# Time-step preparation of an SSD mixer made token-major and moved into the projection before it, with a fourth buffer for broadcast rows

**Profiler page.** How to read it: one execution, slowest core, us unless ns; L and a number is a source line. 1 busy time by engine, 2 the same in 40 slices (tenths; PEclk the granted TensorE clock), 3 DMA queues, 4 the chain that set the end, 5 groups by cost and what they waited for, 6 DMA issues and landing times.

```text
span 2400.5 us, 35971 instructions
## 1 busy us (share of the span) xinstructions
PE 2136.8 (89%) x14406; PEld 1948.2 (81%) x14406; DVE 1231.3 (51%) x1765; ACT 905.5 (38%) x1370; POOL 172.5 (7%) x248
## 2 busy tenths in 40 slices
PE   7998889799999997998688799897599999999990
PEld 5776667699999997998466689896499999999990
DVE  1334541433223325676578857423466666766674
ACT  0033420412112114333235445212456565666654
POOL 2011210000000000000132400000200000000001
PEclk9999999899999998999688999897799999999995
DMA  4236662923123210222245422113467776777765
GB/s 142 71 99 200 211 197 59 399 79 107 53 78 88 73 53 21 85 88 70 77 146 155 145 89 71 63 44 106 167 221 260 236 262 231 232 247 251 251 226 170
DMA packets 295885, 349.31 MB, mean 146 GB/s; under 512 B 10951, under 2 KB 249815, under 8 KB 295723
## 3 DMA queue, kind: packets, MB, share of 16 engines
q1 hardware_dynamic: 282502, 299.67, 39.8%
q0 software_dynamic: 12768, 47.49, 5.3%
q10 hardware_dynamic: 504, 0.60, 0.1%
HBM read 299.87 MB, written 47.85 MB: 145 GB/s over the span
## 4 chain that ended last, share of the span: by engine, by line
PE 81%; DVE 7%; DMA 4%; ACT 4%; issue 2%; POOL 1%; SPq 0%; POOLq 0%; DVEq 0%; ACTq 0%
PE ps L1120 18%; PE ps L1393 9%; PE ps L1137 9%; PE ps L1302 8%; PE ps L1409 8%; PE ps L847 7%; PE ps L1395 6%; PE ps L1051 3%; DMA ring<-cs_rows 2%; PE ps L1396 1%; PE ps L866 1%; PE ps L861 1%; PE ps L1205 1%; PE ps L948 1%; ACT xT L1468 1%
## 5 line engine op out<-in xcount | busy, mean ns | idle before, releaser
L1393 PE MATMUL ps<-xgs,blk_hi 128*128 128x384 f32 x1232 | 245.8, 338 | 2.8 <-DVE xgs L2444 2.8
L2106 DVE TENSOR_TENSOR fw_l<-ring,fw_h 128x1024 fp32r<-128x1024 f32 (+1 forms) x60 | 79.7, 1331 | 286.1 <-ACT fw_h L1607 286.1
L1393 PEld LDWEIGHTS ps<-xgs,blk_hi 128*128 128x128 f32 x1232 | 220.9, 189 | 3.5 <-issue 3.0
L1607 ACT ACTIVATE fw_h<-ring 128x1024 fp32r<-128x1024 f32 (+1 forms) x60 | 68.7, 1149 | 389.4 <-PE ps L1120 334.2
L2439 DVE TENSOR_TENSOR blk_lo<-arena,blk_hi 128x2048 fp32r<-128x2048 f32 (+1 forms) x98 | 197.5, 2023 | 17.6 <-ACT blk_hi L1790 17.6
L1395 PEld LDWEIGHTS ps<-xgs,blk_lo 128*128 128x128 f32 x1408 | 182.5, 192 | 0.0
L1395 PE MATMUL ps<-xgs,blk_lo 128*128 128x192 f32 x1408 | 182.4, 271 | 0.0
L847 PE MATMUL ps<-xT,ring 128*128 128x288 f32 (+1 forms) x672 | 169.6, 416 | 9.2 <-issue 6.5
L1790 ACT ACTIVATE blk_hi<-arena 128x2048 fp32r<-128x2048 f32 (+1 forms) x98 | 165.8, 1704 | 30.7 <-DMA arena<-in_moe_w 30.6
L847 PEld LDWEIGHTS ps<-xT,ring 128*128 128x128 f32 (+1 forms) x672 | 127.3, 190 | 50.2 <-issue 10.0
L1409 PE MATMUL ps<-blk_hi,hs 128*128 128x512 f32 x528 | 150.7, 394 | 0.0
(11 more groups left out here) (472 smaller groups left out, 4008.5 us busy)
## 6 DMA issues: line engine op xcount, KB each, us to landing
arena<-in_moe_w SPq DMA_DIRECT2D x76, 1024.0 KB, 5.4
ring<-in_moe_w SPq DMA_DIRECT2D x50, 1024.0 KB, 5.3
ring<-in_ssd_w_in SPq DMA_DIRECT2D x48, 512.0 KB, 4.6
ring<-in_ffn_w SPq DMA_DIRECT2D x44, 512.0 KB, 5.2
ring<-in_cache_k SPq DMA_DIRECT2D x64, 256.0 KB, 2.9
arena<-in_cache_v SPq DMA_DIRECT2D x48, 256.0 KB, 2.9
arena<-in_moe_w SPq DMA_DIRECT2D x24, 512.0 KB, 4.0
sorted_x<-ring POOLq DMA_DIRECT2D x1, 10752.0 KB, 33.2
```

Of the source, the lines that this page charges most:

```text
L1393: mmul(o[:, 0:2 * CAP], wh[:, k, :], xgs[:, k, :, :].rearrange("p u n -> p (u n)"), start=(k == 0), stop=False)
L1607: f(fw_h[:, n % RAW, 0:K, :], ring[:, m % RAW, 0:K, (n % 2) * P:(n % 2 + 1) * P], ACT.Copy).then_inc(w_hi, 1)
L2106: tt(fw_l[:, n % RAW, 0:K, :], ring[:, m % RAW, 0:K, (n % 2) * P:(n % 2 + 1) * P], fw_h[:, n % RAW, 0:K, :].bitcast(F32), ALU.subtract).th ...
```

**Timings so far.**

| what | us |
|---|---|
| median of 3 runs (lowest, highest) | 2400.26 (2399.02, 2408.41) |
| profiled execution: its own time, span | 2402.28, 2400.5 |
| PE busy | 2136.8 (89%) |
| DVE busy | 1231.3 (51%) |
| ACT busy | 905.5 (38%) |
| POOL busy | 172.5 (7%) |

**Reference program.**

```python
proj = x @ w_in                      # z (2048), xBC (4096), dt (32 heads)
xbc = silu(causal_conv(xbc))
dt = softplus(dt + dt_bias); A = -exp(a_log)
cs = cumsum(dt * A, over the 128 tokens of a chunk)      # sample: over 8 tokens
y  = ((C B^T) * exp(cs_l - cs_s) * causal * dt_s) @ x        # within a chunk
st = B^T (exp(cs_end - cs) * dt * x); h = exp(cs_end) * h + st   # across chunks
y += C h * exp(cs) + d_skip * x
```

**Modification.**

1. The dt columns are loaded first of the projection's weights, multiplied token-major (tokens on the partitions, 32 heads in the columns) right behind the layer norm's output k by k, in bank 7, with the bias as a product of `ones` and a row. Softplus then works on 128x160 instead of 32x576.
2. Its steps are placed into the projection's loop on ACT and DVE: at n=0 (Exp), n=1 (Ln on ACT, eight steps on DVE), n=11 and n=12 (XU - SLOTS - 1 and XU - SLOTS).
3. The cumulated sums are products with masks, done by PE between unit 11 and unit 12 in banks 0 to 2; PE then waits for `cs_ok`, until ACT has copied them out. `run_row`, the scan and the 128 broadcast products fall away; the decays of the sample sequences need two products (`ds_mm`).
4. The rows cs and exp(cs) are stored to DRAM within the projection; row loads begin when the last unit is done.
5. `eb` and `ex` get a fourth buffer, and SP loads a tile's rows one tile earlier. The fourth buffer lies where the second z unit was loaded, which now comes after the chunked part.
6. ACT and POOL no longer wait for the transposed arrays; DVE waits for the last `conv_silu` and begins `pre_x(0, 0)`.

```diff
+            pe.wait_ge(loaded[C_DT % SLOTS], 32 * (C_XBC // SLOTS + 1))
+            mmul(ps[:, 7, 0:5 * SH], ones[0:1, :], dt_row[:].rearrange("p c h -> p (c h)"), start=True, stop=False, skip_group_check=True)
+            for k in range(KD):
+                pe.wait_ge(ln_out, KD + k + 1)
+                for c, (m, c0) in enumerate(CHUNKS):
+                    for r in ((0,) if m == P else (0, NS)):
+                        last = mmul(ps[r:r + m, 7, c * SH:(c + 1) * SH], xT[:, k, c0:c0 + m], ring[:, C_DT % SLOTS, k, 0:SH],
+                                    start=False, stop=(k == KD - 1), skip_group_check=True)
+            last.then_inc(pe_step.sem, 1)
...
+            pe.wait_ge(free["xb"], XU - SLOTS + 1)
+            pe.wait_ge(dve_step.sem, dve_step["dt_ok"])
+            mmul(ps[:, 0, 0:NC], sl_mask[:], l_tok[:, 0:NC], start=True, stop=True)
+            for r in (0, NS):
+                mmul(ps[r:r + NS, 0, NC:NC + SH], seq_mask[:], l_tok[0:NS, NC:NC + SH], start=True, stop=True)
+            mmul(ps[:, 0, 160:160 + NC], ones[:], l_tok[:, 0:NC], start=True, stop=True)
+            for r in (0, NS):
+                mmul(ps[r:r + NS, 0, 160 + NC:160 + NC + SH], seq_full[:], l_tok[0:NS, NC:NC + SH], start=True, stop=True)
+            for c in range(NCH):
+                mmul(ps[0:SH, 1, c * P:(c + 1) * P], l_tok[:, c * SH:(c + 1) * SH], sl_mask[:], start=True, stop=True)
+            mmul(ps[0:SH, 2, 0:NS], l_tok[0:NS, NC:NC + SH], seq_mask[:], start=True, stop=True).then_inc(pe_step.sem, 1)
+            pe.wait_ge(act_step.sem, act_step["cs_ok"])
+            for j in range(SLOTS):
+                xb_unit(XU - SLOTS + j, j)
...
+                if n == 0:
+                    act.wait_ge(dve_step.sem, dve_step["dt_a"])
+                    f(dt_t[2], dt_t[1], ACT.Exp, scale=-1.0)
+                    f(a_row[:], a_row[:], ACT.Exp).then_inc(act_step.sem, 1)
+                if n == 1:
+                    act.wait_ge(dve_step.sem, dve_step["dt_u"])
+                    f(dt_t[1], dt_t[3], ACT.Ln).then_inc(act_step.sem, 1)
+                if n == XU - SLOTS - 1:
+                    act.wait_ge(pe_step.sem, pe_step["tk_mm"])
+                    f(tok[:, 1, :], ps[:, 0, 0:160], ACT.Copy)
+                    f(total, ps[:, 0, 160:320], ACT.Copy)
+                    f(cs_row[:, 0:SEQ], ps[0:SH, 1, :], ACT.Copy)
+                    f(cs_row[:, SEQ:T], ps[0:SH, 2, 0:NS], ACT.Copy).then_inc(act_step.sem, 1)
+                    act.wait_ge(act_step.sem, act_step["cs_ok"])
+                    f(ec_row, cs_row, ACT.Exp)
+                    f(dec_p, total[:, 0:NCH * SH], ACT.Exp)
+                    f(e_seq, total[0:NS, NCH * SH:], ACT.Exp).then_inc(act_step.sem, 1)
+                if n == XU - SLOTS:
+                    act.wait_ge(dve_step.sem, dve_step["wd_r"])
+                    f(dt_t[2], dt_t[2], ACT.Exp).then_inc(act_step.sem, 1)
...
             for g in range(SG):
                 t0 = 2 * g
                 sp.wait_ge(y_ok, t0)
-                if t0 + 2 < XT:
-                    cs_load(t0 + 2)
+                if t0 + 3 < XT:
+                    cs_load(t0 + 3)
                 sp.wait_ge(fs_up, g + 1)
...
-                if t0 + 3 < XT:
+                if t0 + 4 < XT:
                     sp.wait_ge(y_ok, t0 + 1)
-                    cs_load(t0 + 3)
+                    cs_load(t0 + 4)
```

More of the change, by code:

```diff
@@ L363, in build @@
         PRE_UP = dict(x0=1, small=2, x1=3, cb=4)
[L364 removed]
+        cs_out, cs_in, bq_ok = sem("cs_out"), [sem(f"cs_in{n}") for n in range(4)], sem("bq_ok")
         h0_in_s, h0_tr, h0_up, hd_ok = [sem(f"h0_in{n}") for n in range(3)], sem("h0_tr"), sem("h0_up"), sem("hd_ok")
@@ L546, in _ @@
             w = I["ssd_w_in"][0]
+            for h in range(2):
+                sp.dma_start(ring[:, C_DT % SLOTS, 4 * h:4 * h + 4, 0:SH],
+                             w[4 * h * P:(4 * h + 4) * P, 2048 + SCONV:SIN].rearrange("(k p) n -> p k n", p=P)).then_inc(loaded[C_DT % SLOTS], 16)
             with sp.Fori(0, XU // SLOTS) as i:
@@ L552, in _ @@
                         sp.dma_start(dst, src).then_inc(loaded[(C_XBC + j) % SLOTS], 16)
-            load(C_DT, 0, lambda s: [
-                (s[:, 4 * h:4 * h + 4, 0:SH],
-                 w[4 * h * P:(4 * h + 4) * P, 2048 + SCONV:SIN].rearrange("(k p) n -> p k n", p=P)) for h in range(2)])
+            sp.wait_ge(act_step.sem, act_step["cs_ok"])
+            sp.dma_start(CSD[0], cs_row).then_inc(cs_out, 16)
+            sp.wait_ge(act_step.sem, act_step["ec_ok"])
+            sp.dma_start(CSD[1], ec_row).then_inc(cs_out, 16)
             sp.wait_ge(used, SLOTS + C_DT)
[L557 to L562, removed]
             def cs_load(t):
-                n = t % 3
+                n = t % 4
                 sp.dma_start(eb[n], CSD[0, 2 * t:2 * t + 2, :].unsqueeze(0).broadcast_to([P, 2, T])).then_inc(cs_in[n], 16)
@@ L579, in _ @@
             sp.wait_ge(cs_out, 32)
-            cs_load(0)
-            cs_load(1)
             for t in range(3):
+                cs_load(t)
+            for t in range(2):
                 h0_load(t)
+            load(C_Z, 0, pair(w, 0, KD, 0))
+            sp.wait_ge(cv_y, XU + 2)
+            h0_load(2)
             for g in range(SG):
@@ L1123, in _ @@
             layer_norm(1)
-            with pe.Fori(0, XU // SLOTS) as i:
-                for j in range(SLOTS):
[L1128 to L1139, removed]
+            pe.wait_ge(in_small, 64)
@@ new lines, in _, with xb_unit @@
+            last.then_inc(pe_step.sem, 1)
+            def xb_unit(n, j):
+                pe.wait_ge(free["xb"], n + 1)
+                if j == 1:
+                    pe.wait_ge(dve_step.sem, dve_step["dt_a"])
+                for q in range(2):
+                    pe.wait_ge(w_lo, 2 * RAW + TILES * FROUNDS + 2 * n + q + 1)
+                    for part_, (w, a) in enumerate(((xw_h[q], xs_h), (xw_l[q], xs_h), (xw_h[q], xs_l))):
+                        for k in range(KD):
+                            if j == 0 and q == 0 and part_ == 0:
+                                pe.wait_ge(x_lo, KD + k + 1)
+                            for h in range(2):
+                                last = mmul(ps[:, 4 * (j % 2) + 2 * q + h, 0:HALF], w[:, k, :], a[:, k, HALF * h:HALF * (h + 1)],
+                                            start=(part_ == 0 and k == 0), stop=(part_ == 2 and k == KD - 1))
+                    last.then_inc(w_used if q == 0 else used, 1)
@@ L2301, in _ @@
             pre_small(0)
+            dve.wait_ge(pe_step.sem, pe_step["ds_mm"])
+            cp(dec_s[:].rearrange("p t b -> p (t b)"), ps[:, 6, 0:P]).then_inc(dve_step.sem, 1)
             pre_x(0, 1)
```

174 lines of the change are left out of this document (81 added, 93 removed).

**After the run.** Faster: a run takes 2.2% less time than it did.

| | before | after |
|---|---|---|
| median, us (lowest, highest) | 2399.64 (2396.91, 2408.41) | 2345.4 (2344.82, 2346.38) |
| profiled execution: its own time, span | 2402.28, 2400.5 | 2345.83, 2344.2 |

The ratio is 0.9779, its 95% interval 0.9759 to 0.9799: faster by 54 us. Forecast were 2350 and 2338 to 2371. The median of before is here that of four executions, one more than in the table further up, so the two differ by 0.6 us.

The account below looks back on a forecast made before the run. It took three regimes to bound the kernel: PE's unbroken projection, a serial time-step stretch, and a chunked part held by row loads behind stores. Terms summed to -49.9 us on 2402.28, median 2350 us, range 2338 to 2371.

Parts of the forecast that it names:

- Term 1: Serial time-step stretch from the projection's end to DVE's first pre_x: shrinks from 47.3 to 9.9 us, -37.4, then +0.4.
- Term 2: dt product in front of the projection: full clock by 923, dt ends 927.6 to 930; +1 us, ends -0.5 and +6.
- Term 3: Time steps inside the projection loop at n=0 and n=1: slack hides them; 0 us, ends 0 and +4.
- rival (c): ACT's table switches in the projection cost twice the 1.30 us of the rows: +4.7 us, 2355; chance 0.04.
- Term 4: Cut at unit 12, mask products and PSUM copies while PE waits: +4.1 us, ends 3.4 and 5.5.
- Term 5: Chunked part, rows asked for earlier: waits for exps and states shrink, period 22.2 us; -18 us, ends -22 and -3.
- (a): Chunked part gives little: DVE, POOL and the h0 round trip hold the period near 24.5; 2364 us; chance 0.18.
- (b): Projection stalls more, by dt at the low clock, the loop's time steps or both: 2354 to 2359 us; chance 0.10.
- (d): PE keeps its full clock in the chunked part's first group too, saving up to 5 us: 2342; chance 0.06.
- (e): PE's clock falls at the cut and stays 0.50: four units give 2401; chance 0.04 no change, 0.03 slower.

Follow-up runs that it names:

- e3: Changed kernel with its four row buffers, but SP asks for rows in the order of the kernel before: 2364.36 us, ratio 0.9859.
- e4: Changed kernel plus 24 products that nothing reads in PE's idle gap ahead of the dt product: 2338.59 us, ratio 0.9764.
- e5: Changed kernel with the dt product feature-major, 32 records instead of 96, then turned token-major by 6 products: 2342.66 us, ratio 0.9764.
- e1: Kernel before with only the fourth row buffer, rows asked for one tile earlier and the second z load moved: 2374.14 us, ratio 0.9893.
- e2: Changed kernel with three row buffers and SP's row-load order of the kernel before: 2366.3 us, ratio 0.9863.
- e7: Changed kernel run again unchanged, for its spread and its rate of products: 2345.61 us, ratio 0.9778.
- e8: Kernel before run again unchanged, for its rate of products: 2398.97 us, ratio 1.0005.
- e11: Changed kernel plus unread products in PE's idle time from the projection's end to group 0's scan, 24 ahead of final_state(0): 2340.51 us, ratio 0.9755.
- e9: Changed kernel plus unread products in PE's idle time from the projection's end to group 0's scan, 40 ahead of final_state(0): 2342.9 us, ratio 0.9772.
- e12: Changed kernel with feature-major dt product and unread products before group 0's scan, 24 of them ahead of final_state(0): 2334.02 us, ratio 0.9728.

**Why the prediction was right.**

The median was forecast within 5 us, partly by luck: two terms were off by +5.9 and -6.4 us and cancel, and what makes up the difference of 6.4 us on the spans is for the most part not in the sum at all.

**Term 1** was right: 10.3 us from E to `pre_x` where 9.9 was forecast, and nothing was late for want of rows or h0; the +0.4 for the table load and the copy was 0.43. Term 1 is the larger part: e3, which has it without the new order, is 34 us below before.

**Term 2** failed, in one step: "the full clock should be there by 923". I carried the recovery of the earlier trace rows, where wide products ran, over to 96 records of 32 columns. They stayed at 1.2 GHz for their whole 17.7 us; dt's last k ended at 932, not at 927.6 to 930, and unit 0, which then began at the low clock as well, took 14.4 us where 12.8 were counted. It ended 946.35 - 940.89 = 5.5 us later than before, 6.9 with the layer norm's earlier start, against +1. That is beyond the far end of +6, and the sign that I had named for it, dt ending later than 934, was set too late to show it. e4 (most of the idle time removed, clock lost all the same) and e5 (idle time kept, clock back in 4 us) show that it is the form of the product. The cost of a k was right: e4's first 12 records took 1.32 us at the full clock, against 1.2 to 1.4, and at the low one it is 17.65 / 8 = 2.2, against 2.3 to 2.6.

**Term 3** was right: a stall of 0.37 us at n=1 and no other, in the 0 to 1 forecast there. ACT's timeline at n=0:

```profile
947.52 0.35 ACT L1677 ACTIVATE arena<-ps 128x64 f32<-128x64 f32 x2
947.89 1.28 ACT L1696 ACT_TABLE_LOAD   x1
949.18 0.34 ACT L1696 ACTIVATE expand<-expand 128x160 f32<-128x160 f32 x1
```

The load follows at once on the copy, and the Exp on the load: the switch costs 1.3 us, and rival (c) did not happen. The Trainium skill, in ScalarE: Activation LUTs, What ACT_TABLE_LOAD costs, gives 2.66 us with a drain behind the load; these rows leave no room for one.

**Term 4** was right: 3.65 us against 4.1, at the near end: 2.5 for the products (2.6 forecast) and 1.15 for PE's wait for `cs_ok` (1.4 forecast).

**Term 5** was right in its mechanism and too small: -24.4 against -18, beyond its end of -22. e1 shows it alone, e2 and e3 its absence. The waits gave 19.0, near the 18 of the forecast. The mis-sized step is "the period becomes 22.2 us; DVE's 20.8 is the floor": a busy time of DVE read from the trace of before holds what POOL's products beside it added. In the new order the two do not meet in the short casts, DVE's work fell to 19.9 us and the floor with it. The step "`exps` no longer waits" was not quite so either: 14.0 of its 43.1 us of waiting for rows are left, but DVE and PE wait for none of it.

**Not foreseen** were 1.4 us ahead of the layer norm and +1.4 us behind the last group, both within what one program shows between two executions, and 6.2 us in the projection (shorter wide products) and from z to the end. e7 and e8 show that these last two repeat; no run shows their cause.

**The rivals.** (a) did not happen: h0's round trip does not hold the period at 24.5. (b) half happened, by term 2 alone, and was paid back by term 5. (d) did not: group 0 kept its low clock, and e11 puts its price at 4.6 us, near the "up to 5" named; its 2342 was a slip, since 2350 less 5 is 2345. (e) did not at the cut: 2.38 us for the 16 products behind it. But a clock that stays at 0.50 while PE works without a pause, of which it spoke, is what the dt product shows, for 17.7 us and not for whole units.

**What to carry to other kernels.**

When a load stands in a queue behind a store that the queue waits out, ask for it one tile earlier and give it the buffer which that needs; the order is what gains (19 to 24 us here), the buffer by itself gave nothing. Before moving a small product ahead of a big one, cost it at the clock that its own form is seen to run at, and if there is none in the trace, at the low one; here it was cheaper (by 3.85 us) with the long side as the moving one. A busy time of an engine is no floor as long as it holds collisions with another engine (here 20.8 us a group, of which 0.9 went with the order). A median that agrees with a theory proves little when the gain is near the spread between programs (e4 was 7 us faster, and as much of that was there before its edit began to act): read the stretch that the edit should shorten.

**What the runs showed of the hardware.**

- PE, never idle for 17.7 us with 128x128 by 32-column float32 records of 0.184 us, was granted 0.50 all along. Entering such records at 1.00, with gaps of 1.25 and 0.20 us (e4), it was at 0.50 within 3 us and stayed there for the rest of them. With 288-column records after the same 6.61 us of idleness (e5) it was at 0.93 from 916 to 920, 3 to 7 us behind the first of them.
- An idle gap of 3.20 us in group 0 was followed by products at half speed, 7.6 us for what takes 4.1 at the full clock. Products that nothing reads, fitted to the gap, kept it (e11: group 0 in 22.77 us, not 27.23); 3.4 us too many of them gave all but 1.2 us of that back (e9). After the same gap of 3.68 us the low clock was over within 4 us in e4 and lasted some 16 in e5.
- Wide products of the same form, at clock 1.00 and without a gap, took 0.1333 us in one program and 0.1322 in another, and in the feed-forward part 0.1333 in most profiles and 0.1300 in stretches of three (e4, e5, e12). The cause is open.
- A VectorE subtraction of 64x256 elements took 0.42 us alone and 2.00 us where it began 0.22 us behind a GpSimd product of 1.94 us; it ended 0.28 us behind that.
- An activation table load took 1.28 us, and the activation behind it began 1.29 us after the load's start.
